# Rotation by lane shuffles, forgetting attention two heads at a time, and state space decay through an activation's bias

**Profiler page.** How to read it: one execution, slowest core, us unless ns; L and a number is a source line. 1 busy time by engine, 2 the same in 40 slices (tenths; PEclk the granted TensorE clock), 3 DMA queues, 4 the chain that set the end, 5 groups by cost and what they waited for, 6 DMA issues and landing times.

```text
span 2356.3 us, 28751 instructions
## 1 busy us (share of the span) xinstructions
PE 2289.3 (97%) x10284; PEld 1787.8 (76%) x10284; DVE 1425.7 (61%) x2192; ACT 750.3 (32%) x1037; POOL 0.2 (0%) x4
## 2 busy tenths in 40 slices
PE   7999899999999998999999989989989999999998
PEld 5777688888876665788888767678768877888886
DVE  5666654554347887655444475577755556888744
ACT  4545332222234443322222222235432323222222
POOL 0000000000000000000000000000000000000000
PEclk9999999999999999999999989999999999999999
DMA  4112133333321111333333321122223333333332
GB/s 126 54 53 58 50 95 101 89 99 91 98 78 54 53 54 36 92 96 98 98 94 92 92 56 48 51 55 63 54 76 94 92 99 87 101 95 98 94 98 85
DMA packets 368643, 188.37 MB, mean 80 GB/s; under 512 B 8968, under 2 KB 368185, under 8 KB 368569
## 3 DMA queue, kind: packets, MB, share of 16 engines
q1 hardware_dynamic: 368569, 187.36, 27.8%
HBM read 185.24 MB, written 2.10 MB: 80 GB/s over the span
## 4 chain that ended last, share of the span: by engine, by line
PE 88%; DVE 8%; ACT 2%; issue 2%; DMA 0%; DVEq 0%; SPq 0%; ACTq 0%
PE lin L1507 75%; PE S L1531 1%; PE ob L1562 1%; PE S L1786 1%; PE S L1544 1%; DVE w_lo L825 1%; PE ob L1801 1%; PE ob L1658 1%; DVE dmax L940 1%; PE S L1549 1%; PE S L1534 1%; PE S L1627 0%; DVE prob L953 0%; PE ob L1650 0%; PE misc L1638 0%
## 5 line engine op out<-in xcount | busy, mean ns | idle before, releaser
L516 ACT ACTIVATE w_hi<-raw 128x1024 fp32r<-128x1024 f32 x361 | 380.9, 1056 | 841.9 <-PE lin L1507 829.4
L825 DVE TENSOR_TENSOR w_lo<-raw,w_hi 128x1024 fp32r<-128x1024 f32 x361 | 441.1, 1222 | 214.1 <-ACT w_hi L516 213.3
L1507 PE MATMUL lin<-h_hi,w_hi 128*128 128x512 f32 x1928 | 495.8, 399 | 7.3 <-DVE exact L1399 2.8
L1507 PE MATMUL lin<-h_lo,w_hi 128*128 128x512 f32 x1928 | 480.8, 391 | 0.0
L1507 PE MATMUL lin<-h_hi,w_lo 128*128 128x512 f32 x1928 | 477.8, 390 | 0.0
L1507 PEld LDWEIGHTS lin<-h_hi,w_hi 128*128 128x128 f32 x1928 | 362.2, 190 | 91.9 <-issue 10.8
L1507 PEld LDWEIGHTS lin<-h_hi,w_lo 128*128 128x128 f32 x1928 | 361.3, 188 | 74.8 <-issue 0.5
L1507 PEld LDWEIGHTS lin<-h_lo,w_hi 128*128 128x128 f32 x1928 | 359.6, 188 | 75.0 <-issue 1.4
L1507 PE MATMUL lin<-gu_hi,w_lo 128*128 128x512 f32 x528 | 134.9, 395 | 0.0
L1507 PE MATMUL lin<-gu_lo,w_hi 128*128 128x512 f32 x528 | 134.9, 395 | 0.0
L1507 PE MATMUL lin<-gu_hi,w_hi 128*128 128x512 f32 x528 | 134.9, 395 | 0.0
(11 more groups left out here) (306 smaller groups left out, 2351.5 us busy)
## 6 DMA issues: line engine op xcount, KB each, us to landing
raw<-in_w_in_dram SPq DMA_DIRECT2D x108, 512.0 KB, 3.8
raw<-in_w_gate_dram SPq DMA_DIRECT2D x44, 512.0 KB, 3.8
raw<-in_w_up_dram SPq DMA_DIRECT2D x44, 512.0 KB, 3.8
raw<-in_ffn_up_dram SPq DMA_DIRECT2D x44, 512.0 KB, 3.8
raw<-in_w_down_dram SPq DMA_DIRECT2D x32, 512.0 KB, 3.8
raw<-in_w_out_dram SPq DMA_DIRECT2D x24, 512.0 KB, 3.8
raw<-in_ffn_down_dram SPq DMA_DIRECT2D x16, 512.0 KB, 3.7
raw<-in_w_down_dram SPq DMA_DIRECT2D x16, 384.0 KB, 3.3
```

What stands on the lines that cost most here:

```text
L516: act.activation(w_hi[u.slot][:, :, :], raw[u.slot][:, :, :], ACT.Copy).then_inc(hi_ready, 1)
L825: dve.tensor_tensor(w_lo[u.slot][:, :, :], raw[u.slot][:, :, :], w_hi[u.slot][:, :, :].bitcast(f32), ALU.subtract).then_inc(lo_ready, 1)
L1507: ins = pe.matmul(acc, (wh, wh, wl)[part][:, k, :], (hi, lo, hi)[part][:, k0 + k, :], start=first and part == 0 and k == 0, stop=last and ...
```

**Starting point.**

| what | value |
|---|---|
| time, median | 2361.26 us |
| profiled execution: time, span | 2358.07 us, 2356.3 us |
| TensorE matmul busy | 2289.3 us, 97% |
| VectorE, ScalarE busy | 1425.7 us (61%), 750.3 us (32%) |
| 740 to 800 us (second block's attention): TensorE, VectorE, ScalarE busy | 59.27, 48.67, 25.97 of 60 us |
| 1620 to 1680 us (state space): TensorE, VectorE, ScalarE busy | 59.73, 43.98, 34.73 of 60 us |
| masks of the second block's scores (L1629), 64 products | 14.0 us busy |
| TensorE's waits for forgetting attention's probabilities (L1791, L1801) | 1.5 + 1.8 us |

**Computes.**

```python
# block 2, differential attention: q and k are normalised per head, then the first 16 of 64 lanes are rotated
q = rms_norm(q, q_g); k = rms_norm(k, k_g)
rot = concatenate([x1 * cos - x2 * sin, x2 * cos + x1 * sin])   # x1, x2: lanes 0..7 and 8..15
s = where(key_chunk <= q_chunk, q @ k.T * scale, -1e30)         # chunks of 64 positions
o = (softmax(s_1) - lam * softmax(s_2)) @ v
o = rms_norm(o, sub_g)
# block 3, forgetting attention: 8 heads of 64
c = cumsum(log_sigmoid(f_logit + f_bias))
p = softmax(where(k_pos <= q_pos, q @ k.T * scale + c_q - c_k, -inf)); o = p @ v
# block 3, state space: 16 heads of 64, chunks of 128 positions
L = exp(segsum(dt * A))          # exp(cs[l] - cs[s]) for s <= l, else 0
y = (cb * L) @ xd + off_diagonal_part(states)
```

**Change tried.**

- Second block: the matrix `rope_swap` goes. The raw q or k is multiplied by a cosine table that holds the gain already; a copy with its lanes exchanged by a shuffle is multiplied by a sine table with gain and sign; the sum is multiplied by the inverse norm. Turned differences and values are copied out of PSUM by ScalarE instead of VectorE; the copy `o_raw` goes; the output's sum of squares has a bank of its own. The mask adds 64 columns instead of 128.
- Forgetting attention: the two heads of a pair go through the same step together, in two double banks instead of four single ones; ScalarE copies the turned probabilities and values. A third linear unit is moved into the last pair.
- State space: the segment sums are no longer built by TensorE. ScalarE forms `relu(c[s] - c[l])` from the broadcast sums with a per-partition bias (`cT`), then `exp(-x)`; the causal mask is multiplied into `CB`.
- The arena's start is moved to a multiple of 512 bytes from `h_hi`.

```diff
 # second block, VectorE
-                def qk_gain(n, j):
-                    s.did(dve.scalar_tensor_tensor(q_n[:, :], q_raw[:, :], g, q_rs[:, :], ALU.mult, ALU.mult))
-                def qk_turn(n, j):
-                    s.did(dve.tensor_tensor(q_c[:, :], q_n[:, :], cosT[:, :], ALU.mult))
-                    dve.wait_ge(df_rot, n.of(2, j + 1))
-                    s.did(dve.tensor_tensor(q_n[:, :], (ob, S[0])[j][:, :], sinT[:, :], ALU.mult))
-                    s.did(dve.tensor_tensor((qb, kb)[j][n.slot][:, :], q_c[:, :], q_n[:, :], ALU.add))
+                def qk_parts(n, j, begun=True):
+                    s.did(dve.tensor_tensor(q_n[:, :], q_raw[j][:, :], (cosT, cosK)[j][:, :], ALU.mult))
+                    s.did(dve.stream_shuffle(q_c[:, :], q_raw[j][:, :], SWAP))
+                def qk_turn(n, j):
+                    s.did(dve.tensor_tensor(q_c[:, :], q_c[:, :], (sinT, sinK)[j][:, :], ALU.mult))
+                    s.did(dve.tensor_tensor(q_n[:, :], q_n[:, :], q_c[:, :], ALU.add))
+                def qk_scaled(n, j):
+                    s.did(dve.tensor_tensor((qb, kb)[j][n.slot][:, :], q_n[:, :], q_rs[:, :], ALU.mult))
 # second block, TensorE
-                def qk_swap(n, j):
-                    pe.wait_ge(df_qk, n.of(8, 4 * j + 1))
-                    pe.matmul((ob, S[0])[j][:, :], table("rope_swap"), q_n[:, :], start=True, stop=True).then_inc(df_rot, 1)
-                        ins = pe.matmul(S[2 * (i % 2) + m][:, P * i:N], table_r("ident"), table_r("hide_diff"), start=False,
-                                        stop=True, skip_group_check=True)
+                        ins = pe.matmul(S[2 * (i % 2) + m][:, N - 64:N], table_r("hide_diff")[rows_, :],
+                                        table_r("pick")[rows_, 0:1].to_broadcast([64, 64]), start=False, stop=True,
+                                        skip_group_check=True)
 # forgetting attention, TensorE
-                    for a in range(2):
-                        products(n, a)
-                        for i in range(NB):
-                            scores(n, a, i)
-                        if a == 0:
-                            turn_values(n)
...
-                        for i in range(NB):
-                            turn(2 * n + a, i)
-                        if n < 3:
-                            linear(n + 1, 1 + a, (0,) if a == 0 else (1, 2))
-                        weigh(n, a)
+                    scores(n, 0)
+                    scores(n, 1)
+                    turn_values(n)
+                    fill(0, (0, 1))
+                    turn(n, 0)
+                    turn(n, 1)
+                    fill(0, (2,))
+                    scores(n, 2)
+                    scores(n, 3)
+                    fill(1, (0, 1, 2))
+                    if n < 3:
+                        fill(2, (0,))
+                    turn(n, 2)
+                    turn(n, 3)
+                    fill(2, (1, 2) if n < 3 else (0, 1, 2))
+                    weigh(n)
-                for k, src in enumerate((fd_z, fd_l)):
+                for k, src in enumerate((fd_z, fd_l, fd_c)):
 # state space, TensorE
-                    for a in range(2):
-                        pe.wait_ge(sd_E, 2 * n + a + 1)
-                        for c in range(NB):
-                            pe.matmul(S[a][:, k], c_minus[:, k], pick.to_broadcast([P, P]), start=False, stop=True,
-                                      skip_group_check=True)
-                            ins = pe.matmul(S[a][:, k], table_r("ident"), table_r("hide_ssd"), start=False, stop=True,
-                                            skip_group_check=True)
-                        ins.then_inc(sd_seg, 1)
 # state space, ScalarE
+                    for a in range(2):
+                        for c in range(NB):
+                            k = slice(P * c, P * c + P)
+                            act.activation(L[a][:, k], S[a][:, k], ACT.Relu, scale=-1.0,
+                                           bias=cT[:, c, 2 * n + a:2 * n + a + 1]).then_inc(sd_gap, 1)
+                        act.wait_ge(sd_gap, NB * (2 * n + a + 1))
+                        act.activation(L[a][:, :], L[a][:, :], ACT.Exp, scale=-1.0).then_inc(sd_L, 1)
                     if n == 4:
                         group_scale(0)
-                    for a in range(2):
-                        act.wait_ge(sd_seg, 2 * n + a + 1)
-                        act.activation(L[a][:, :], S[a][:, :], ACT.Exp).then_inc(sd_L, 1)
 # placement
-        arena0 = top[0]
+        arena0 = top[0] + (h_hi_at - top[0]) % 512
```

More of the change, by code:

```diff
@@ L39 @@
 T_HALF_PI = T_EPS + 1
-T_EXACT = T_HALF_PI + 1
+T_SIGN = T_HALF_PI + 1
+T_EXACT = T_SIGN + 1
 T_COLS = T_EXACT + len(EXACT) * P
 POOL_WINDOWS = (2, 4, 8, 16)
+SWAP = [n + 8 for n in range(8)] + [n for n in range(8)] + [n for n in range(16, 32)]
 X_Q, X_F, X_Z, X_XS = 512, 2048, 2056, 3080
@@ L78, in shape_tables @@
     out[:, T_HALF_PI] = np.pi / 2
+    out[:, T_SIGN] = np.where(lane < 8, -1.0, 1.0)
     return out
@@ L237, in three_blocks @@
         new = place(mix0)
-        q_raw, q_sq, q_rs, q_n, q_c = (new(f"q_{k}", [P, SEQ]) for k in ("raw", "sq", "rs", "n", "c"))
+        q_raw = [new(f"q_raw{j}", [P, SEQ]) for j in range(2)]
+        q_sq, q_rs, q_n, q_c = (new(f"q_{k}", [P, SEQ]) for k in ("sq", "rs", "n", "c"))
+        cosK, sinK = new("cosK", [P, SEQ]), new("sinK", [P, SEQ])
         prob = [[new(f"prob{s}{m}", [P, SEQ]) for m in range(2)] for s in range(2)]
@@ L242, in three_blocks @@
         dmax, dsum, dinv = (new(f"d{k}", [P, 2, 2]) for k in ("max", "sum", "inv"))
-        o_raw, o_sq, o_rs, o_n = (new(f"o_{k}", [P, SEQ]) for k in ("raw", "sq", "rs", "n"))
+        o_sq, o_rs, o_n = (new(f"o_{k}", [P, SEQ]) for k in ("sq", "rs", "n"))
         new = place(0)
@@ L258, in three_blocks @@
         fvt = [new(f"fvt{s}", [P, NB, P]) for s in range(2)]
-        fprob = [new(f"fprob{s}", [P, SEQ]) for s in range(2)]
-        fprobT = new("fprobT", [P, NB, SEQ])
-        fmax, fsum, finv = (new(f"f{k}", [P, 4]) for k in ("max", "sum", "inv"))
+        fprob = [new(f"fprob{s}", [P, 2, SEQ]) for s in range(2)]
+        fmax, fsum, finv = (new(f"f{k}", [P, 4, 2]) for k in ("max", "sum", "inv"))
+        new = place(32 * 1024)
+        fprobT = new("fprobT", [P, 2, NB, SEQ])
         new = place(64 * 1024)
@@ L281, in three_blocks @@
         fd_0, fd_c = new("fd_0", [48, SEQ]), new("fd_c", [48, SEQ])
-        new = place(99 * 1024)
-        fprob += [new(f"fprob{s}", [P, SEQ]) for s in (2, 3)]
         new = place(103 * 1024)
@@ L289, in three_blocks @@
         dtT = new("dtT", [P, 2, NB, 16])
+        cT = new("cT", [P, NB, 16])
         new = place(64 * 1024)
@@ L601, in qk_scale, with keep_turned, values @@
                     act.activation(q_rs[:, :], q_rs[:, :], ACT.Exp, scale=-0.5).then_inc(df_rs, 1)
+                def keep_turned(n, i):
+                    if i == 0:
+                        act.wait_ge(df_pv, n.of(1, 1))
+                    act.wait_ge(df_tr, n.of(4, i + 1))
+                    act.activation(diffT[:, 0:i + 1, P * i:P * i + P],
+                                   misc[:, 0:P * (i + 1)].rearrange("p (j c) -> p j c", c=P), ACT.Copy).then_inc(df_copied, 1)
+                def values(n):
+                    act.wait_ge(df_vtr, n.of(1, 1))
+                    act.activation(vt[n.slot][:, :, :], misc[:, :].rearrange("p (b c) -> p b c", b=NB), ACT.Copy)\
+                       .then_inc(df_vt, 1)
                 def out_norm(n):
-                    act.wait_ge(df_o, n.of(4, 1))
-                    act.activation(o_sq[:, :], o_raw[:, :], ACT.Square).then_inc(df_osq, 1)
+                    act.wait_ge(df_pv, n.of(1, 2))
+                    act.activation(o_sq[:, :], ob[:, :], ACT.Square).then_inc(df_osq, 1)
                     act.wait_ge(df_osum, n.of(1, 1))
-                    act.activation(o_rs[:, :], ob[:, :], ACT.Ln, scale=1.0 / P, bias=eps_col).then_inc(df_ors, 1)
-                    act.wait_ge(df_ors, n.of(2, 2))
+                    act.activation(o_rs[:, :], S[2][:, :], ACT.Ln, scale=1.0 / P, bias=eps_col).then_inc(df_ors, 1)
+                    act.wait_ge(df_ors, n.of(2, 3))
                     act.activation(o_rs[:, :], o_rs[:, :], ACT.Exp, scale=-0.5).then_inc(df_ors, 1)
@@ L615, in head @@
                     exps(n, 1)
+                    keep_turned(n, 0)
                     if not last:
                         qk_square(n + 1, 0)
+                    keep_turned(n, 1)
+                    if not last:
                         hi(u + 2)
@@ L622, in head @@
                         qk_scale(n + 1, 0)
+                    keep_turned(n, 2)
+                    if not last:
                         qk_square(n + 1, 1)
                         hi(u + 3)
+                    keep_turned(n, 3)
+                    if not last:
                         qk_scale(n + 1, 1)
                     out_norm(n)
+                    if not last:
```

(190 more changed lines are left out.)

102 lines of the change are left out of this document (35 added, 67 removed).

**Outcome.** Change in run time: -2.6%.

The changed kernel takes 2301.16 us (median of four runs, 2294.29 to 2302.77), against 2361.41 us before: ratio 0.9742, 95% interval 0.972 to 0.9764. The profiled execution has 2300.40 us and a span of 2298.6 us.

The account below looks back on a forecast made before the run. The prediction took TensorE, busy for 97% of the span, to bound both stages. Savings of 15.5 + 2 + 11 + 2 less 1 us for set-up and small transposes made 29.5 us, so 2332 us, 2318 to 2347 in 8 cases of 10.

Parts of the forecast that it names:

- Forgetting attention keeps its products; of the 3.3 us of waits in the table I count 2 us as saved.: Forgetting attention: TensorE's products stay as they were, and only 2 us of its 3.3 us of waits are saved.
- 16 of them are 15.5 us: Second block: VectorE lane shuffles replace the rotation's swaps on TensorE, 0.97 us each, so 16 swaps save 15.5 us.
- keeps up: Second block: VectorE, busy 48.7 of 60 us, does more for the rotation, hands off or drops copies, and keeps pace.
- The narrower masks give perhaps 2 us more of the 14.0 in the table.: Second block: narrower masks save perhaps 2 us of the 14.0 us in the table, on top of the swaps.
- I count 1.4 us per pair, 11 us in all: State space: dropping 16 small decay products (1.68 us per pair of heads) saves 1.4 us per pair, ScalarE taking the work.
- The way to the other side, a table of its own for Relu,: State space: Relu's separate function table costs four more 1.28 us loads per pair on ScalarE, giving 2371 us; slower 0.05.

**Why the forecast was half of what came.**

The forecast was 29.5 us less; 60 us came. The main cause of the outcome is that the new order of forgetting attention puts the two heads' half-size products beside each other, and TensorE runs such neighbours at the same time. Sixteen weighted sums now take 2.31 us where eight took 2.29, and both heads' score products 2.94 us where one head's took 2.36. That is 4.05 us per pair of heads and 16 us over four pairs, of the 24.3 us by which forgetting attention's stretch (from its first scores to the state space) became shorter. With that pairing undone, for scores and weighted sums, the kernel took 2323.54 us instead of 2301.16 (20 us by the ratios to the kernel before), and the stretch went from 141.7 us to 165.1. The second cause is the place of the arena, 13 to 14 us. Two terms of the sum erred the other way and hid part of the miss: 17.5 us were forecast for the second block and its stretch lost 8.0; 11 us were forecast for the state space and it lost 7.9.

**"Forgetting attention keeps its products; of the 3.3 us of waits in the table I count 2 us as saved."** This is the step that failed most. The products stayed, but their count says nothing of their cost. A score product uses 64 rows of the array, a weighted sum fills 64 output lanes. Before, the eight weighted sums of one head stood in a row, all into the same lanes; now those of the two heads alternate between the halves, and with the sums put head after head again the step took 3.86 us instead of 2.31. The Trainium skill says this under TensorEngine Tiling (Array Packing), Tiling Modes: "Tiles operate independently", and different tiles can run in parallel. These traces agree: 16 instructions in 2.31 us against 8 in 2.29. The lengths of single instructions hide it; only the distance between starts shows it.

Undoing the pairing costs 1.55 us for the sums and 2.94 us for the scores per pair, 18 us over four pairs. This is more than the 16 us that pairing saved against the kernel before, because in that run a head's score products are also split by other products, and take 2.94 us instead of 2.36. So it is partly chance that its stretch of 165.1 us lies so near the 166.0 us of before. The waits were mis-sized as well: the 3.3 us went, and 3.4 us more of the same kind, which the table did not show because they came in small pieces while VectorE delivered the probabilities block by block (the transposes took 11.5 us before and 8.1 after). Pairing and waits together are 23 of the 24.3 us. The granted clock of the stretch also rose, from 0.96 to 0.98; no run separates its share.

**The arena's move had no term in the sum.** The diff showed it, the forecast passed it over. With the arena 128 bytes past a multiple of 512 from `h_hi`, eight products on the arena's activations took 1.865 us, with it on such a multiple 1.814, and at 256 past as little. That is 6.4 ns on some 2,500 products, or 16 us by this count. The move alone, made in the kernel before, gave a ratio of 0.9939, or 14 us; taken out of the changed kernel it gave 13 us back. What makes the difference was not tried.

**The swaps: "16 of them are 15.5 us", and VectorE "keeps up".** The products went, but VectorE did not deliver in time. It was busy for 179.5 of 221.6 us before and 163.9 of 213.6 after, so there was room. The order was the fault: it took the next head's raw key out of the accumulator after the last mix, ScalarE squared it late, and TensorE stood 1.11 us per head waiting for the squares, 7.8 us in all. Taken one step earlier, the wait vanished and the kernel took 2288.45 us. So of the 23 us that swaps and masks took off TensorE's list in this stretch only 8.0 left the time: TensorE's idle time rose from 3.3 to 12.9 us, and its granted clock fell from 1.00 to 0.98. A busy share of 81% was read as slack; slack in the mean is none at the one value that TensorE needs next.

**"The narrower masks give perhaps 2 us more of the 14.0 in the table."** Mis-sized. The first two query blocks' scores with masks took 1.70 us of TensorE per head before:

```profile
792.01 0.49 PE L1627 MATMUL S<-kb,qb 64*128 64x128 f32 x4
792.44 0.44 PE L1629 MATMUL S<-exact 128*128 128x128 f32 x2
...
793.71 2.06 PE L1507 MATMUL lin<-h_hi,w_hi 128*128 128x512 f32 x8
```

and 0.99 us after:

```profile
783.16 0.49 PE L1668 MATMUL S<-kb,qb 64*128 64x128 f32 x4
783.40 0.28 PE L1671 MATMUL S<-exact 64*128 64x64 f32 x2
...
784.15 2.11 PE L1548 MATMUL lin<-h_hi,w_hi 128*128 128x512 f32 x8
```

The other two blocks, without their waits, took about 0.3 us less each. That is near 1.3 us per head and 10 us over eight. The new masks use 64 rows per half: the first of them starts 0.24 us after the first score product instead of 0.43, and two of them take 0.11 us instead of 0.36. This reading comes from the two traces; no run took the masks alone.

**"I count 1.4 us per pair, 11 us in all", in the state space.** The rate was about right, the sum too high. The 1.68 us behind it were read from the second of the 16 small products; they begin at 1642.73, and hold TensorE for 2.14 us:

```profile
1642.73 0.62 PE L1889 MATMUL S<-exact,c_minus 128*128 128x128 f32 x1
```

Of this, 0.36 us returned in the weight products behind them (2.26 us for eight instead of 1.90), and an undisturbed pair went from 17.01 to 15.44 us, 1.57 less. But the stretch lost 7.9 us, not 11. The pair in which ScalarE also scales a finished group went from 17.35 to 18.76 us. By the timelines that work stood in ScalarE's wait for the decay products before and now stands behind eight Relu; no run moved it alone. TensorE's waits for VectorE's `xdd` in the stage, of which this pair has one, grew from 3.6 to 7.4 us.

**The way to the other side, a table of its own for Relu,** did not come: the trace after shows exponentials, four Relu in 1.14 us and the next exponential with no load between them. The Trainium skill has the rule under ScalarE: Activation LUTs, in the section on table sets: cheap functions, relu among them, are in every set. The trace agrees.

The direction was right, and so was the bound: TensorE was busy for 97% of the span before and after. What failed was the pricing of its list: products that stay were taken to cost what they cost before, though their order decides which of them run at the same time.

**What to carry to other kernels.**

When TensorE bounds, price its work by the distance between starts in the timeline, and look for half-size products (64 rows or 64 output lanes) whose neighbour uses the same half: alternating the two heads here made sixteen weighted sums as short as eight (2.31 and 2.29 us), without one instruction less. Check where activations lie that TensorE streams: one line of placement was worth 14 us here. And when work moves to an engine with a free fifth, look up which of its results the bounding engine waits for next, and put that one first.

**What was not expected of the hardware.**

- Products of 128x128 by 128x512 took 233 ns from start to start when the streamed tile lay 128 bytes past a multiple of 512 from another that runs at 227 ns, and 227 ns at 0 and 256 bytes past.
- Sixteen products into 64 lanes took 2.31 us alternating between the halves, and 3.86 us half after half.
- A lane shuffle of 128x512 f32 took 0.74 us on VectorE, hardly more than a multiplication of the same size (0.69 us).
